# A transformer kernel's first stage: half of the modulation by matmuls with the vectors stationary, in a new load order

## The chip, the cores and the metric

The kernel runs on one core of one Trainium2 chip. The core has a matrix engine (TensorE, called PE in the profile, with its weight loads on a row of their own, PEld), a vector engine (VectorE, DVE), a scalar engine (ScalarE, ACT), GpSimd (POOL) and SyncE (SP), which here only issues transfers. The metric is the time of one execution on the device, in microseconds (us).

## The reference, cut to what matters

The whole computation is two transformer blocks on 512 latent tokens (`x`) and 256 context tokens (`ctx`) of width 1024. Only the start of the first block is touched. There a vector `c` (and another, `c_ctx`) gives a shift and a scale for each of the 1024 features, both sets of tokens are normalized, scaled and shifted with them, and the result goes through the projection `w_in`:

```
mod_x = (silu(c) @ w_mod + b_mod)                # 6 chunks of 1024
mod_c = silu(c_ctx) @ w_mod + b_mod
sh_m, sc_m, ... = split(mod_x, 6)                # chunk 0: shift, chunk 1: scale
csh_m, csc_m, ... = split(mod_c, 6)
hx = rms_norm(x, g_pre_mix) * (1 + sc_m) + sh_m
hc = rms_norm(ctx, g_pre_mix) * (1 + csc_m) + csh_m
... = project(hx, w_in); ... = project(hc, w_in) # 22 units of 128 output columns
```

## The kernel before

Tokens lie along the free dimension and features on the 128 partitions, in KT = 8 tiles of 128 features: `X` is 8 tiles of 128 x 512, `Xc` 8 tiles of 128 x 256. Each engine has one program in a fixed order, written out by hand; engines meet through counting semaphores (`wait_ge`). SyncE issues all loads of this stage in one queue, in program order.

**Modulation.** The first stage needs 16 columns of 128 numbers for each of the two vectors: columns 0 to 7 are the shift, 8 to 15 the scale. Each needs a 128 x 1024 piece of `w_mod`, 512 KB, called a unit here; `MOD_ORDER` gives the order in which the 16 units are loaded (the unit at place x goes to `wraw` for x < 4, otherwise to `mfirst`). Two ways are in use. `modulation(m)` on TensorE takes 8 tiles of the unit as stationary operand and streams the two vectors past them, 2 columns each, into PSUM bank 7; in the profile an f32 matmul stands as two records, so it shows as 16. `first_modulations(m)` on VectorE multiplies the unit, laid out the other way, by the broadcast vectors `crow_t` and sums along the free dimension, one operation for each vector. Before, columns 0 to 5 are done by TensorE (`MOD_ON_PE` = 6) and ten by VectorE (`MOD_ROWS`: 8 to 15, then 6 and 7).

**Norm.** ScalarE squares the tiles of `X` and `Xc` into two buffers (`sqb`), and TensorE sums them over the features with a matmul against `ones` (`squares_total(0)` for `X`, `squares_total(1)` for `Xc`, line 699). A square may overwrite a buffer only when the matmul two before it is done. ScalarE then makes `rstd` and `rstdc` with a logarithm and an exponential.

**H.** When the scale is there (`a_mix`, `a_ctx`), VectorE's `scaled` makes the scaled tiles `tb` (4 buffers). When the shift is there (`m_cols`), ScalarE's `high` writes the rounded half of `H` and VectorE's `low` the rest. `H` (for x) and `Hc` (for ctx) are the moving operands of the projection. The weights of a projection unit are split in the same way, by `split_hi` on ScalarE and `split_lo` on VectorE (`w_lo` counts these).

**Projection.** TensorE runs, for each of 22 units, 24 matmuls of 512 columns on `H` (3 for each of 8 tiles; `latent_part`) and, for the first ten units, 24 of 256 columns on `Hc`, all at line 612. Before, units 0 and 1 run on `H` first, then both on `Hc`; each tile of `H` and `Hc` is waited for by the matmuls of unit 0.

**Order on the engines before.** TensorE: `modulation(0..2)`, `squares_total(0)`, `modulation(3..5)`, `squares_total(1)`, then the projection. VectorE: eight of its ten columns, `a_mix`, four `scaled` tiles, its last two columns, the shift into columns (line 1857), then `split_lo`, `low` and `scaled`. The loads: small tables, the two `crow` vectors, units 0 to 5, `X`, units 6 to 12, `Xc`, units 13 to 15, three small matrices, and the weights of the projection.

Of the kernel before, what the change touches and what calls it, by code (L numbers as in the profile page):

```python
# [22 lines left out]
ALU = mybir.AluOpType  # L23
# [33 lines left out]
        ("freq", 1), ("fb1", 1), ("fb2", 1), ("fb3", 1), ("eps", 1), ("c", 3 * KT)]  # L57
# [65 lines left out]
def build(nc, xT, ctxT, cols, mats, w, rope, rdist, crow, mod_x, mod_w, mod_c, posT, fw, fwout, decay, fwd, inv, out):  # L123
    def sb(name, at, shape, dt=F32):
        return nc.alloc_sbuf_tensor_at(name, shape, dt, offset=BASE + at)

    with ExitStack() as stack:
# [340 lines left out]
        def _(sp):  # L468
# [36 lines left out]

            sp.dma_start(ones[:, :], mats[0]).then_inc(s_small, 16)
# [17 lines left out]
            for i in range(22):  # L524
                load_static("w_in", i)
# [107 lines left out]
        def _(pe):  # L633
# [511 lines left out]
        def _(act):  # L1145
# [61 lines left out]
            for kt in range(2, KT):  # L1207
                square(KT + kt, Xc[:, kt, :], LC)
# [3 lines left out]
            split_hi(act, "w_in", 1)  # L1212
            act.wait_ge(n_acc, 2 * KT)
# [3 lines left out]
            for kt in range(4, KT):  # L1217
                high(0, kt, H[:, 0, kt, :], mod_col(0, kt))
# [523 lines left out]
        def _(dve):  # L1742
# [89 lines left out]
            for m in MOD_ROWS[3:8]:  # L1832
                first_modulations(m)
# [13 lines left out]
            dve.wait_ge(a_md, 2 * KT)  # L1847
# [9 lines left out]
            VE.tensor_tensor(der("mod", 0, 2 * MOD_ON_PE), PS[:, 7, 0:2 * MOD_ON_PE], col("b_mod", 0, 2 * MOD_ON_PE),  # L1857
                             ALU.add).then_inc(m_cols, 1)
# [738 lines left out]
```

## Time and profile before

| | |
|---|---|
| time, median of 3 runs | 1455.22 us (1454.46 to 1457.55) |
| the profiled execution | 1458.64 us, span 1456.8 us |
| busy share over the span | PE 96%, PEld 75%, DVE 62%, ACT 37%, POOL 7% |
| chain that ended last | PE 90%, DVE 6%, ACT 1%, DMA 1% |
| mean granted TensorE clock | 0.986 |

The span runs from the first to the last instruction of the profiled execution, and all times in rows are counted from its start. "Busy" of an engine is the time in which one of its instructions was under way. The granted clock is 1.0 for 2.4 GHz and 0.5 for 1.2 GHz; up to 25.66 us no change of the clock is recorded and the rows say 1.00, whatever the engine really ran at. The first stage, to which the change is confined, takes about the first 70 of the 1457 us.

### The profile page before, as it was taken

How to read it: one execution, taken by the hardware profiler on the slowest of the kernel's cores; microseconds unless marked ns; L12 is line 12 of the kernel's file. 1: busy time of each engine (PE TensorE's matmuls, PEld its weight loads, DVE VectorE, ACT ScalarE, POOL GpSimd, SP SyncE). 2: the span in 40 equal slices, each digit the busy share in tenths (PEclk: the TensorE clock that was granted, in tenths of full speed). 3: DMA queues.
4: the chain of work that ended last, by engine and by line, in shares of the span. 5: the costliest groups of instructions: out<-in, count | busy, mean ns of one | idle time of the engine just before them, and what ended most of it. 6: DMA issues, size and time to landing. Idle time of an engine off the chain costs nothing.

```text
span 1456.8 us, 16583 instructions
## 1 busy us (share of the span) xinstructions
PE 1400.1 (96%) x6118; PEld 1094.1 (75%) x6118; DVE 906.7 (62%) x1221; ACT 534.0 (37%) x750; POOL 105.8 (7%) x117
## 2 busy tenths in 40 slices
PE   7899999999979999999999899999989999999996
PEld 5688887666748888888885387778857888888885
DVE  6745687785186666663235784878548878875222
ACT  3423353554353223223222553433443333333121
POOL 0002630000300000000110030000110000000010
PEclk9899999999989999999999999999999999999998
DMA  9424330122226666664521022220213233233311
GB/s 382 148 95 152 115 106 21 44 87 87 87 102 230 217 214 217 220 233 158 157 83 44 29 87 73 73 101 29 74 57 102 87 101 101 86 112 119 99 59 58
DMA packets 44801, 169.19 MB, mean 116 GB/s; under 512 B 5547, under 2 KB 6123, under 8 KB 43724
## 3 DMA queue, kind: packets, MB, share of 16 engines
q1 hardware_dynamic: 43340, 165.60, 33.4%
q0 software_dynamic: 1408, 2.89, 0.7%
q8 instruction: 33, 0.54, 0.2%
q14 instruction: 20, 0.16, 0.0%
HBM read 163.49 MB, written 2.10 MB: 114 GB/s over the span
## 4 chain that ended last, share of the span: by engine, by line
PE 90%; DVE 6%; ACT 1%; DMA 1%; issue 1%; SPq 0%; POOL 0%; DVEq 0%; ACTq 0%
PE PS L612 73%; PE PS L1012 3%; PE PS L906 2%; PE PS L626 2%; DVE sink L1803 1%; DVE tb L1747 1%; DMA mfirst<-mod_x 1%; PE PS L1125 1%; PE PS L871 1%; DVE H L1747 1%; PE PS L872 1%; PE PS L699 1%; PE PS L894 1%; PE PS L893 1%; PE PS L768 1%
## 5 line engine op out<-in xcount | busy, mean ns | idle before, releaser
L612 PE MATMUL PS<-H,wsp 128*128 128x512 f32 x3504 | 812.1, 392 | 7.1 <-DVE H L1747 3.8
L612 PEld LDWEIGHTS PS<-H,wsp 128*128 128x128 f32 x3504 | 655.9, 188 | 156.2 <-issue 10.2
L601 DVE TENSOR_TENSOR wsp<-wraw,wsp 128x1024 fp32r<-128x1024 f32 (+1 forms) x182 | 236.8, 1302 | 409.4 <-ACT wsp L595 409.0
L595 ACT ACTIVATE wsp<-wraw 128x1024 fp32r<-128x1024 f32 (+1 forms) x182 | 202.7, 1114 | 519.3 <-PE PS L612 508.4
L612 PE MATMUL PS<-hid,wsp 128*128 128x512 f32 x1056 | 240.0, 389 | 0.0
L612 PEld LDWEIGHTS PS<-hid,wsp 128*128 128x128 f32 x1056 | 198.2, 188 | 41.8 <-issue 0.8
L1747 DVE SCALAR_TENSOR_TENSOR cva<-PS,dert,cva 128x441 f32<-128x441 f32 (+2 forms) x176 | 122.3, 695 | 5.5
L1949 DVE CUSTOM_DVE_ANT_0 sink<-mring,crow_t,colt 128x1024 bf16<-128x1024 f32 x56 | 71.7, 1280 | 0.4
L1670 POOL COPY acc<-sqb 128x512 f32<-128x512 f32 x4 | 4.4, 1095 | 784.6 <-ACT sqb L1461 284.1
L1673 POOL TENSOR_TENSOR acc<-acc,sqb 128x512 f32<-128x512 f32 x24 | 41.2, 1718 | 200.4 <-ACT sqb L1648 82.6
L1445 ACT ACTIVATE hid<-hv 128x512 f32 (+1 forms) x22 | 13.9, 632 | 71.3 <-DVE hv L2177 71.3
L1747 DVE SCALAR_TENSOR_TENSOR ca<-cb__147,colt,ca 128x512 f32<-128x512 f32 x40 | 33.8, 845 | 7.3 <-ACT ca L1527 6.5
L626 PE MATMUL PS<-H,wsp 128*128 128x512 f32 x96 | 28.6, 464 | 9.0 <-DVE H L1747 9.0
L2030 DVE TENSOR_REDUCE dert<-PS 128x1 f32<-128x768 f32 x32 | 29.9, 952 | 9.3 <-PE PS L872 9.2
L1627 ACT ACTIVATE sl<-cva,colt 128x512 f32<-128x512 f32 x22 | 16.0, 725 | 51.8 <-DVE cva L1747 51.8
L1693 POOL DMA_DIRECT2D RS<-RU x44 | 22.2, 510 | 173.2 <-ACT RU L1268 137.1
L626 PEld LDWEIGHTS PS<-H,wsp 128*128 128x128 f32 x96 | 21.0, 229 | 17.4 <-issue 9.3
L699 PE MATMUL PS<-sqb,ones 128*128 128x512 f32 (+1 forms) x48 | 26.2, 706 | 6.7 <-ACT sqb L1169 6.7
L1169 ACT ACTIVATE sqb<-X 128x512 f32<-128x512 f32 x32 | 19.9, 627 | 31.2 <-DMA X<-xT 9.4
L612 PEld LDWEIGHTS PS<-Hc,wsp 128*128 128x128 f32 x240 | 30.0, 192 | 0.7
L612 PE MATMUL PS<-Hc,wsp 128*128 128x256 f32 x240 | 30.2, 283 | 0.0
L1012 PE MATMUL PS<-zN,fwdt 128*128 128x512 f32 x64 | 28.8, 592 | 0.0
(278 smaller groups left out, 1320.6 us busy)
## 6 DMA issues: line engine op xcount, KB each, us to landing
mring<-mod_c SPq DMA_DIRECT2D x56, 512.0 KB, 4.6
wraw<-w_ffn_in SPq DMA_DIRECT2D x44, 512.0 KB, 3.4
wraw<-w_up SPq DMA_DIRECT2D x44, 512.0 KB, 3.2
wraw<-w_hy_in SPq DMA_DIRECT2D x24, 512.0 KB, 3.2
wraw<-w_w_in SPq DMA_DIRECT2D x22, 512.0 KB, 3.3
wraw<-w_ffn_out SPq DMA_DIRECT2D x16, 704.0 KB, 4.2
wraw<-w_down SPq DMA_DIRECT2D x16, 704.0 KB, 4.1
mfirst<-mod_x SPq DMA_DIRECT2D x12, 512.0 KB, 16.7
```

The lines of the kernel that those rows point to most:

```text
L595: nc.scalar.activation(wsp[:, o % 2, 0, 0:n], wraw[:, g % RAW, 0:n], ACT.Copy).then_inc(w_hi, 1)
L601: nc.vector.tensor_tensor(wsp[:, o % 2, 1, 0:n], wraw[:, g % RAW, 0:n], wsp[:, o % 2, 0, 0:n].bitcast(F32), ALU.subtract).then_inc(w_lo, 1)
L612: mm = nc.tensor.matmul(psum, wsp[:, o % 2, a, wk * P:(wk + 1) * P], h[:, b, kt, :], start=first and kt == kts[0] and (a, b) == (0, 0), st ...
L626: mm = nc.tensor.matmul(psums[u], wsp[:, (o + u) % 2, a, kt * P:(kt + 1) * P], h[:, b, kt, :], start=kt == 0 and (a, b) == (0, 0), stop=kt ...
L699: nc.tensor.matmul(PS[:, bank, 0:n], ones[:, :], sqb[:, q % 2, 0:n], start=kt == 0, stop=kt == KT - 1).then_inc(n_acc, 1)
L906: nc.tensor.matmul(out_bank(h), V[:, kt, h % 2 * HD:h % 2 * HD + P], p_tile(v), start=kt == 0, stop=kt == 5).then_inc(a_pv, 1)
L1012: mm = nc.tensor.matmul(PS[:, b0 + a, :], fwdt[:, a, mt, f * P:(f + 1) * P], src[:, (a // 2) * 2 + mt, c * 512:(c + 1) * 512], start=mt == ...
L1673: PL.tensor_tensor(acc_of(k), acc_of(k), sqb[:, q % 2, 0:n], ALU.add).then_inc(n_acc, 1)
L1693: ins = pool.dma_start(moved_tile(n)[to:to + HALF, :], RU[of:of + HALF, n % 2, 0:L])
L1747: return VE.scalar_tensor_tensor(out=o, in0=a, scalar=s, in1=b, op0=op0, op1=op1)
L1949: VE.tensor_tensor_reduce((sink_w if m - 16 < MOD_W else sink)[:, :], unit, crow_t[:, which, :], 1.0, bias, ALU.mult, ALU.add, to).then_in ...
L2030: VE.tensor_reduce(der("mx", u), PS[:, b:b + 2, :].rearrange("p a b -> p (a b)")[:, 0:LA], mybir.AxisListType.X, ALU.max).then_inc(a_mx, 1)
```

## The change

The shift (columns 0 to 7) is no longer made column by column. All of it goes to TensorE in another form, `shift_slice(kt)`: slice kt of `w_mod`, 128 inputs by the 1024 shift outputs, is now the moving operand, in two matmuls of 512 columns, and the two vectors' 128 numbers are the stationary one (2 columns wide). Eight slices add up in PSUM, in banks 3 and 4, to two rows of 1024 numbers. ScalarE copies one half of the rows to a tile `shrow`, VectorE the other, and eight small matmuls against a 2 x 2 identity (`id2`) turn them into columns in bank 7. Column 15 of the scale goes to TensorE too, by the old `modulation`; VectorE keeps seven columns, 8 to 14. `MOD_PE` lists TensorE's, in order.

The load order is new: unit 0 goes ahead of the `crow` vectors, `X` comes after four units in place of six, `Xc` after all 16 units and the first two weights of the projection. ScalarE's squares of `Xc` stand behind the first tiles of `H` in place of ahead of them, and TensorE's `squares_total(1)` with them: units 0 and 1 of the projection are interleaved on `H`, in tiles 0 to 3, 4 and 5, and 6 and 7, with `squares_total(1)` ahead of the last part.

```
-MOD_ORDER = (8, 0, 9, 1, 10, 2, 11, 12, 3, 13, 14, 4, 15, 5, 6, 7)
-MOD_ON_PE = 6
-MOD_ROWS = (8, 9, 10, 11, 12, 13, 14, 15, 6, 7)
+MOD_ORDER = (0, 8, 1, 9, 2, 10, 3, 11, 4, 12, 5, 13, 14, 6, 15, 7)
+MOD_PE = (0, 1, 2, 3, 4, 5, 6, 15, 7)
+MOD_ROWS = (8, 9, 10, 11, 12, 13, 14)
...
# SyncE
             sp.dma_start(colt[:, :], cols).then_inc(s_cols, 16)
+            load_first(0)
             for v in range(2):
                 sp.dma_start(crow_t[:, v, :], crow[:, 2 * v]).then_inc(s_crow, 16)
             sp.dma_start(ones[:, :], mats[0]).then_inc(s_small, 16)
-            for x in range(6):
+            for x in range(1, 4):
                 load_first(x)
             for k0 in (0, KT // 2):
                 sp.dma_start(X[:, k0:k0 + KT // 2, :], xT[:, k0:k0 + KT // 2]).then_inc(s_x, 16)
-            for x in range(6, 13):
+            for x in range(4, 16):
                 load_first(x)
+            load_static("w_in", 0)
+            load_static("w_in", 1)
             sp.dma_start(Xc[:, :, :], ctxT).then_inc(s_xc, 16)
-            for x in range(13, 16):
-                load_first(x)
...
# TensorE
             pe.wait_ge(silu_c, 1)
-            for m in range(3):
-                modulation(m)
+            def shift_slice(kt):
+                x = MOD_ORDER.index(kt)
+                first_landed(pe, x)
+                for half in range(2):
+                    mm = nc.tensor.matmul(PS[0:2, 3 + half, :],
+                                          dert[:, DER["silu_c"] + 3 * kt:DER["silu_c"] + 3 * kt + 2],
+                                          first_unit(x)[:, half * 512:(half + 1) * 512],
+                                          start=kt == 0, stop=kt == KT - 1)
+                mm.then_inc(mod_done, 1)
+            for kt in range(2):
+                shift_slice(kt)
             pe.wait_ge(s_small, 16)
             squares_total(0)
-            for m in range(3, MOD_ON_PE):
-                modulation(m)
-            squares_total(1)
+            for kt in range(2, 7):
+                shift_slice(kt)
+            modulation(15)
+            shift_slice(7)
+            pe.wait_ge(m_row, 2)
+            for m in range(KT):
+                mm = nc.tensor.matmul(PS[:, 7, 2 * m:2 * m + 2], shrow[0:2, m * P:(m + 1) * P],
+                                      colt[0:2, COL["id2"]:COL["id2"] + 2], start=True, stop=True)
+            mm.then_inc(mod_done, 1)
...
+            pe.wait_ge(w_lo, ORD["w_in"] + 1)
+            latent_part(0, range(0, 4))
+            pe.wait_ge(w_lo, ORD["w_in"] + 2)
+            latent_part(1, range(0, 4))
+            latent_part(0, range(4, 6))
+            latent_part(1, range(4, 6))
+            squares_total(1)
+            latent_part(0, range(6, KT))
+            latent_part(1, range(6, KT))
...
# ScalarE
-            act.wait_ge(s_xc, 16)
-            for kt in range(2):
-                square(KT + kt, Xc[:, kt, :], LC)
+            act.wait_ge(mod_done, len(MOD_PE))
+            SC.activation(shrow[0:2, 0:512], PS[0:2, 3, :], ACT.Copy).then_inc(m_row, 1)
             split_hi(act, "w_in", 0)
...
# VectorE
-            dve.wait_ge(a_md, 2 * KT)
+            dve.wait_ge(a_md, 2 * len(MOD_ROWS))
+            dve.wait_ge(mod_done, len(MOD_PE) - 1)
+            own(VE.tensor_tensor(der("mod", 30, 2), PS[:, 7, 30:32], col("b_mod", 30, 2), ALU.add))
...
             scaled(0, X, "a_mix", (0, 1, 2, 3))
-            for m in MOD_ROWS[8:]:
-                first_modulations(m)
-            dve.wait_ge(a_md, 2 * (16 - MOD_ON_PE))
-            dve.wait_ge(mod_done, MOD_ON_PE)
...
+            dve.wait_ge(mod_done, len(MOD_PE))
+            VE.tensor_copy(shrow[0:2, 512:D], PS[0:2, 4, :]).then_inc(m_row, 1)
+            dve.wait_ge(mod_done, len(MOD_PE) + 1)
+            VE.tensor_tensor(der("mod", 0, 2 * KT), PS[:, 7, 0:2 * KT], col("b_mod", 0, 2 * KT), ALU.add).then_inc(m_cols, 1)
             split_lo(dve, "w_in", 0)
             dve.wait_ge(m_cols, 1)
-            lows(0, 0, H, lambda kt: mod_col(0, kt), X, "a_mix", range(0, 5))
+            lows(0, 0, H, lambda kt: mod_col(0, kt), X, "a_mix", range(0, 4))
             split_lo(dve, "w_in", 1)
-            lows(0, 0, H, lambda kt: mod_col(0, kt), X, "a_mix", range(5, KT))
+            lows(0, 0, H, lambda kt: mod_col(0, kt), X, "a_mix", range(4, KT))
```

How the instructions stand now, at three places. TensorE from the start of its program to the first sum of squares, the rest of the modulation and the second sum of squares, before (`dert` holds the vectors, `wraw` and `mfirst` the units, `PS` is PSUM; the shape is that of the output, and a count at the end is of equal instructions):

```order
L647 MATMUL PS<-dert,wraw 128x2 x16
L647 MATMUL PS<-dert,mfirst_112 128x2 x8
L699 MATMUL PS<-sqb,ones 128x512 x8
L647 MATMUL PS<-dert,mfirst_115 128x2 x8
L647 MATMUL PS<-dert,mfirst_118 128x2 x8
L647 MATMUL PS<-dert,mfirst_120 128x2 x8
L699 MATMUL PS<-sqb,ones 128x256 x8
```

And after, to the matmuls that make columns of the rows:

```order
L711 MATMUL PS<-wraw,dert 2x512 x4
L702 MATMUL PS<-sqb,ones 128x512 x8
L711 MATMUL PS<-mfirst_112,dert 2x512 x2
L711 MATMUL PS<-mfirst_114,dert 2x512 x2
L711 MATMUL PS<-mfirst_116,dert 2x512 x2
L711 MATMUL PS<-mfirst_118,dert 2x512 x2
L711 MATMUL PS<-mfirst_121,dert 2x512 x2
L650 MATMUL PS<-dert,mfirst_122 128x2 x8
L711 MATMUL PS<-mfirst_123,dert 2x512 x2
L727 MATMUL PS<-colt,shrow 128x2 x8
```

Two slices stand ahead of the first sum of squares and six behind it, and the second sum of squares has left this stretch. TensorE right behind, before (units 0 and 1 of the projection, up to the first other work):

```order
L699 MATMUL PS<-sqb,ones 128x256 x8
L612 MATMUL PS<-H,wsp 128x512 x48
L612 MATMUL PS<-Hc,wsp 128x256 x48
L722 MATMUL PS<-ident,VT 128x128 x6
L639 MATMUL PS<-posb,fwb 64x512
```

And after:

```order
L615 MATMUL PS<-H,wsp 128x512 x36
L702 MATMUL PS<-sqb,ones 128x256 x8
L615 MATMUL PS<-H,wsp 128x512 x12
L615 MATMUL PS<-Hc,wsp 128x256 x48
L742 MATMUL PS<-ident,VT 128x128 x6
```

The second sum of squares now stands behind 36 of the 48 matmuls on `H`. ScalarE in the same place, before (`sqb<-Xc` is a square, `wsp<-wraw` a `split_hi`, `H<-tb` a `high`, `accc` and `rstdc` the norm of the context):

```order
L1169 ACTIVATE sqb<-Xc 128x256 x2
L595 ACTIVATE wsp<-wraw 128x1024
L1169 ACTIVATE sqb<-Xc 128x256 x6
L1174 ACTIVATE H<-tb,dert 128x512 x4
L595 ACTIVATE wsp<-wraw 128x1024
L1214 ACTIVATE accc<-PS,colt 128x256
L1216 ACTIVATE rstdc<-accc 128x256
L1174 ACTIVATE H<-tb,dert 128x512 x4
L1174 ACTIVATE Hc<-tb,dert 128x256 x8
```

And after:

```order
L1229 ACTIVATE shrow<-PS 2x512
L598 ACTIVATE wsp<-wraw 128x1024
L1199 ACTIVATE H<-tb,dert 128x512 x4
L598 ACTIVATE wsp<-wraw 128x1024
L1199 ACTIVATE H<-tb,dert 128x512 x2
L1194 ACTIVATE sqb<-Xc 128x256 x2
L1199 ACTIVATE H<-tb,dert 128x512 x2
L1194 ACTIVATE sqb<-Xc 128x256 x6
L1245 ACTIVATE accc<-PS,colt 128x256
L1247 ACTIVATE rstdc<-accc 128x256
L1199 ACTIVATE Hc<-tb,dert 128x256 x8
```

All squares of `Xc` and the norm `rstdc` now come behind the `high` of six or eight tiles of `H`.

## Rows read from the trace of the kernel before

**Rows 1.** Windows: us, busy by engine (instructions), granted clock, DMA share, GB/s.

```profile
15.00:20.00 5.00, 5.00 (x25) 5.00 (x25) 3.20 (x11) 0.00 (x0) 0.00 (x0) 1.00 1.00 414
...
35.00:40.00 5.00, 2.92 (x14) 2.01 (x14) 4.86 (x11) 1.65 (x3) 0.00 (x0) 0.59 1.03 370
```

**Rows 2.** VectorE's timeline: start, length, line, op, names, shapes, count [idle before].

```profile
17.09 0.58 DVE L1827 TENSOR_SCALAR dert<-dert 128x8 f32<-128x8 f32 x3
17.71 0.63 DVE L1829 TENSOR_SCALAR dert<-dert,colt 128x8 f32<-128x8 f32 x4
21.44 1.28 DVE L1803 CUSTOM_DVE_ANT_0 sink<-mfirst,crow_t,colt 128x1024 bf16<-128x1024 f32 x1 [3.09 <-DMA mfirst<-mod_x]
...
35.16 0.37 DVE L1747 SCALAR_TENSOR_TENSOR dert<-dert,colt 128x8 f32<-128x8 f32 x2
35.56 2.74 DVE L1747 SCALAR_TENSOR_TENSOR tb<-X,dert,rstd 128x512 f32<-128x512 f32 x4
...
43.64 0.17 DVE L1857 TENSOR_TENSOR dert<-PS,colt 128x12 f32<-128x12 f32 x1
...
44.86 1.41 DVE L1747 SCALAR_TENSOR_TENSOR H<-tb,dert,H 128x512 fp32r<-128x512 f32 x2
...
50.82 1.22 DVE L601 TENSOR_TENSOR wsp<-wraw,wsp 128x1024 fp32r<-128x1024 f32 x1
...
53.94 1.67 DVE L1747 SCALAR_TENSOR_TENSOR tb<-Xc,dert,rstdc 128x256 f32<-128x256 f32 x4
...
55.85 0.88 DVE L1747 SCALAR_TENSOR_TENSOR Hc<-tb,dert,Hc 128x256 fp32r<-128x256 f32 x2
...
60.73 0.38 DVE L1870 MEMSET V<- 128x384 f32 x1
```

**Rows 3.** TensorE's timeline, the same columns.

```profile
20.93 9.71 PE L699 MATMUL PS<-sqb,ones 128*128 128x512 f32 x16 [0.38 <-ACT sqb L1169]
30.48 5.42 PE L647 MATMUL PS<-dert,mfirst 128*128 128x2 f32 x48
...
52.76 9.37 PE L612 MATMUL PS<-H,wsp 128*128 128x512 f32 x33 [1.50 <-DVE H L1747]
61.97 5.92 PE L612 MATMUL PS<-Hc,wsp 128*128 128x256 f32 x48
67.72 0.82 PE L722 MATMUL PS<-ident,VT 128*128 128x128 f32 x6
...
69.47 5.74 PE L612 MATMUL PS<-H,wsp 128*128 128x512 f32 x24
```

**Rows 4.** Windows from the first matmul on H, columns as in the first group.

```profile
45.75:52.76 7.01, 4.52 (x16) 2.48 (x16) 7.01 (x11) 5.05 (x9) 0.00 (x0) 1.00 0.23 75
52.76:61.97 9.21, 9.21 (x34) 7.43 (x34) 8.28 (x20) 3.75 (x8) 0.00 (x0) 0.81 0.17 57
...
67.72:150.00 82.28, 82.28 (x471) 70.31 (x470) 45.83 (x67) 26.29 (x38) 10.31 (x21) 1.00 0.40 127
```

**Rows 5.** ScalarE's timeline around the norms.

```profile
20.16 1.15 ACT L1169 ACTIVATE sqb<-X 128x512 f32<-128x512 f32 x2 [9.45 <-DMA X<-xT]
...
47.26 0.45 ACT L1214 ACTIVATE accc<-PS,colt 128x256 f32<-128x256 f32 x1
47.74 0.42 ACT L1216 ACTIVATE rstdc<-accc 128x256 f32<-128x256 f32 x1
```

**Rows 6.** TensorE's timeline at a later stage: f32 matmuls of 512 columns back to back.

```profile
789.71 1.88 PE L1012 MATMUL PS<-HP,fwdt 128*128 128x512 f32 x4
791.43 1.88 PE L1012 MATMUL PS<-HM,fwdt 128*128 128x512 f32 x4
```

**Rows 7.** VectorE's copy out of PSUM, 768 columns.

```profile
80.43 0.95 DVE L1966 COPY V<-PS 128x768 f32<-128x768 f32 x1
```

**Rows 8.** TensorE's weight loads at the last squares of Xc.

```profile
43.22 0.30 PEld L699 LDWEIGHTS PS<-sqb,ones 128*128 128x128 f32 x2 [0.41 <-ACT sqb L1169]
...
43.72 0.30 PEld L699 LDWEIGHTS PS<-sqb,ones 128*128 128x128 f32 x2 [0.20 <-ACT sqb L1169]
```

More of the change, by code:

```diff
@@ L56 @@
         ("dec_p", 8), ("key_pos", 4), ("sel", 1),
-        ("freq", 1), ("fb1", 1), ("fb2", 1), ("fb3", 1), ("eps", 1), ("c", 3 * KT)]
+        ("freq", 1), ("fb1", 1), ("fb2", 1), ("fb3", 1), ("eps", 1), ("c", 3 * KT), ("id2", 2)]
 COL = {}
@@ L205, in build @@
         PB = sb("PB", o_t, [P, 6, L])
+        shrow = sb("shrow", o_r + 40 * K, [2, D])
         mfirst = [sb(f"mfirst{i}", o_h + 4 * K * i, [P, U1]) for i in range(8)] + \
@@ L322, in build @@
         o_ev = sem("o_ev")
+        m_row = sem("m_row")
         k_abs, k_sum, k_inv = sem("k_abs"), sem("k_sum"), sem("k_inv")
@@ L479, in load_static @@
                         m = MOD_ORDER[ordinal]
-                        if m < MOD_ON_PE:
-                            sp.wait_ge(mod_done, m + 1)
+                        if m in MOD_PE:
+                            sp.wait_ge(mod_done, MOD_PE.index(m) + 1)
                         else:
@@ L493, in load_loop @@
                         load(name, i, (START[name] + first + u) % RAW, w[name][i * RAW + (first + u)])
-            sp.dma_start(colt[:, :], cols).then_inc(s_cols, 16)
-            for v in range(2):
-                sp.dma_start(crow_t[:, v, :], crow[:, 2 * v]).then_inc(s_crow, 16)
             def load_first(x):
@@ L504, in load_first @@
                     sp.dma_start(mfirst[x - RAW][:, :], mod_x[x - RAW]).then_inc(mfirst_on[x - RAW], 16)
+            sp.dma_start(colt[:, :], cols).then_inc(s_cols, 16)
+            load_first(0)
+            for v in range(2):
+                sp.dma_start(crow_t[:, v, :], crow[:, 2 * v]).then_inc(s_crow, 16)
             sp.dma_start(ones[:, :], mats[0]).then_inc(s_small, 16)
-            for x in range(6):
+            for x in range(1, 4):
                 load_first(x)
@@ L524, in _ @@
             for i in range(22):
-                load_static("w_in", i)
+                if i >= 2:
+                    load_static("w_in", i)
                 if i in (2, 3):
@@ L772, in key_states, with latent_part @@
                 mm.then_inc(g_st, 1)
-            def latent_part(n):
-                return split_matmuls(pe, ORD["w_in"] + n, PS[:, n % 2, :], H, range(KT), 0, True, True,
+            def latent_part(n, kts=range(KT)):
+                return split_matmuls(pe, ORD["w_in"] + n, PS[:, n % 2, :], H, kts, 0, kts[0] == 0, kts[-1] == KT - 1,
                                      (n_h, 0) if n == 0 else None)
+            pe.wait_ge(w_lo, ORD["w_in"] + 1)
[7 more added lines that the diff above has]
+            latent_part(1, range(6, KT))
             for n in range(22):
@@ L782, in _ @@
                     pe.wait_ge(q_ev, n - 1)
-                if n != 1:
                     mm = latent_part(n)
-                if n == 0:
-                    pe.wait_ge(w_lo, ORD["w_in"] + 2)
-                    latent_part(1)
                 if n < NCTX:
@@ L1202, in _ @@
             SC.activation(der("gam", 0, 8), der("lg_p", 0, 8), ACT.Exp, scale=float(P)).then_inc(r_kd, 1)
-            act.wait_ge(s_xc, 16)
-            for kt in range(2):
-                square(KT + kt, Xc[:, kt, :], LC)
+            act.wait_ge(mod_done, len(MOD_PE))
+            SC.activation(shrow[0:2, 0:512], PS[0:2, 3, :], ACT.Copy).then_inc(m_row, 1)
             split_hi(act, "w_in", 0)
-            for kt in range(2, KT):
-                square(KT + kt, Xc[:, kt, :], LC)
             act.wait_ge(m_cols, 1)
@@ L1212, in _ @@
             split_hi(act, "w_in", 1)
+            for kt in range(4, 6):
+                high(0, kt, H[:, 0, kt, :], mod_col(0, kt))
+            act.wait_ge(s_xc, 16)
+            for kt in range(2):
+                square(KT + kt, Xc[:, kt, :], LC)
+            for kt in range(6, KT):
+                high(0, kt, H[:, 0, kt, :], mod_col(0, kt))
+            for kt in range(2, KT):
+                square(KT + kt, Xc[:, kt, :], LC)
             act.wait_ge(n_acc, 2 * KT)
@@ L1216, in _ @@
             SC.activation(rstdc[:, :], accc[:, :], ACT.Exp, scale=-0.5).then_inc(n_rs, 1)
-            for kt in range(4, KT):
-                high(0, kt, H[:, 0, kt, :], mod_col(0, kt))
             for kt in range(KT):
@@ L1831, in _ @@
             ins.then_inc(m_arg, 1)
-            for m in MOD_ROWS[3:8]:
+            for m in MOD_ROWS[3:]:
                 first_modulations(m)
@@ L2543 @@
     rows_a = rows_of(a["w_mod"][0])
-    first = np.stack([mod1[m] if m < MOD_ON_PE else rows_a[m] for m in MOD_ORDER])
+    by_input = np.stack([mod1[m].reshape(P, KT, P) for m in range(KT)], 2).transpose(1, 0, 2, 3).reshape(KT, P, D)
+    first = np.stack([by_input[m] if m < KT else mod1[m] if m in MOD_PE else rows_a[m] for m in MOD_ORDER])
     weights = dict(
@@ L2572 @@
         eps=np.full((P, 1), EPS, np.float32),
-        c=np.stack([columns(a["c"][0]), columns(a["c_ctx"]), columns(a["c_2"][0])], 2).reshape(P, -1))
+        c=np.stack([columns(a["c"][0]), columns(a["c_ctx"]), columns(a["c_2"][0])], 2).reshape(P, -1), id2=np.eye(P, 2))
     cols = np.concatenate([parts[name] for name, _ in COLS], 1).astype(np.float32)
```

2 lines of the change are left out of this document (removed).

## The prediction

> **What bounds the kernel now.** I read the windows over the first stage first, then each engine's timeline there, then windows again behind it. The windows show the transfers full at 414 GB/s from 15 to 20 us and still full at 35 to 40 [rows 1]: a unit of 512 KB takes 524288 / 414 = 1.27 us, and what is loaded when goes by the order of the queue. VectorE's timeline shows it waiting for a unit until 21.44 and then working without a gap [rows 2]: five columns of the modulation to 35.16 (2.74 each), the gains and four scaled tiles, two more columns, then at 43.64 the shift, `split_lo` and, at 44.86, the first `low`. TensorE hangs on it: in 45.75 to 52.76 it is busy 4.52 of 7.01 us [rows 4], and at 52.76 the last wait is for VectorE's H [rows 3]. From 52.76 it has work all the time: 33 matmuls on H, 48 on Hc from 61.97 to 67.72, and then 82.28 busy of 82.28 us to 150 [rows 3, 4]. So a later or earlier 67.72, the end of units 0 and 1, moves the end of the kernel by as much. The place where VectorE's chain meets TensorE is 44.86, and I split the sum there: before, 22.86 us lie between 44.86 and 67.72.
>
> **The change, front half: when does the first `low` start?** VectorE loses three columns, 3 x 2.74 = 8.2 us. Its new floor: `X` comes after four units in place of six, so the first unit behind `X` that VectorE wants (place 5, before place 6) lands one unit earlier, at 21.44 - 1.27 = 20.2. Five columns (10 to 14) are 13.7, and the small operations that fell into its idle time (17.09 to 18.34, 1.2 [rows 2]) now stand behind the first of these: 35.1. But now it waits for TensorE, twice.
>
> TensorE: two slices go ahead of `X`, unseen. `X` was there at 20.16 [rows 5] and now is at 20.16 - 2.54 = 17.6; the squares and their sum took from there to 30.48 [rows 3], 10.3 us, so they end at 27.9. A slice is two f32 matmuls of 512 columns, four passes. Those of a later stage, back to back at full clock, start every 1.72 us for four passes [rows 6], with 128 stationary columns in place of 2; I find no row where fewer stationary columns made one shorter and take 1.72. Five slices (2 to 6) end at 36.5. Column 15 by the old way takes a third of 5.42 [rows 3], 1.8: 38.3. Slice 7: 40.0. Their loads, full rate assumed, land before each is wanted (the last some ten units after 20.2, about 33.5), so TensorE is the bound here, not the transfers.
>
> VectorE gets column 15 at 38.3: an addition (0.2), gains and four scaled tiles (35.16 to 38.30, 3.1 [rows 2]) end at 41.6. Then its half of the rows' copy: 512 columns from PSUM, where 768 took 0.95 [rows 7], by columns an estimate of 0.65 (ScalarE's half runs beside the scaled tiles): 42.2. The eight small matmuls are as many as one old column has, 1.8, or twice that at half clock: 44.1. Addition and `split_lo`, 43.64 to 44.86, are 1.2 [rows 2]: the first `low` starts at 45.4, **0.5 us later** than before, although VectorE has 8.2 us less to do. TensorE's six slices (10.3 us) have come in place of three columns (5.42), and copy and columns stand on the path.
>
> **Back half: 44.86 to 67.72.** Before, TensorE summed the context's squares in VectorE's shadow, ahead of H, and `rstdc` was there at 48.2 [rows 5], long before VectorE wanted it at 53.94. Now that sum stands behind 36 of the 48 matmuls on H, and everything for Hc stands behind the sum. Step by step from the first `low`: seven `low` and `scaled` at 0.66 (nine of them lie between 44.86 and 50.82 [rows 2]) and the second `split_lo`, 1.13, make 5.8 to the release of unit 1. Then 24 matmuls on H without a wait at 5.74 per 24 [rows 3]: 5.7, and 0.1 to start. The eight squares: two are ready, 0.86 (half a slice's passes, half as wide: 0.43 each); six go round between ScalarE and TensorE, 0.50 each by the last two at full clock [rows 8]: 3.9 together. Logarithm and exponential 0.9 [rows 5]. Four scaled tiles and `centre`, 53.94 to 55.85, 1.9 [rows 2]; the last twelve matmuls on H (2.9) hide behind these. VectorE's twelve operations to the last Hc tile, 55.85 to 60.73, 4.9. That tile's three matmuls of unit 0, 0.4, and unit 1's 24 on Hc, half of 5.92 [rows 3], 2.9. The sum is 26.5 against 22.86: **3.7 us more**. The interleaving does fill TensorE's gap before the last H tiles; what is late next is Hc.
>
> The clock: the 22.86 hold one fall. After the piecemeal stretch (4.52 of 7.01 busy) the granted clock is 0.81 over 52.76 to 61.97 [rows 4], and 33 matmuls take 9.37 where 33 x 0.239 would be 7.9 [rows 3]: 1.5 us. My 26.5 has none, but Hc is now fed piecemeal (three matmuls of 0.12 each 0.8 us for 4.9 us). No fall costs 0, one costs 1.5, a second at the start of H another 1.5. I take 1.0, near the row, since the thin stretch is 4.9 us and that one was 7.0.
>
> Moves with one answer: ScalarE's squares behind `high` are ready before TensorE comes to them; the two `w_in` weights ahead of `Xc` land at about 36, wanted after 40; `Xc` lands at 39, wanted at 49. SyncE's new waits (`mod_done` 1, `a_md` 2) are over when it comes there, so nothing queued behind them is held. These cost nothing; were `Xc` 10 us late, it would cost what is missing.
>
> **Sum.** 0.5 + 3.7 + 1.0 = 5.2 us more. The profiled execution took 1458.64, so its like would take 1463.8; the median of the runs lies 3.4 lower, 1455.22, and gives **1460.4**.
>
> **Rivals.** (a) The slices run at half clock. From 30.48 TensorE did nothing but 2-column matmuls with full weights, busy all the while, and the clock fell in 35 to 40 (0.59 [rows 1]). If matmuls that use 2 of 128 stationary columns let it fall in the same way, 5.4 us after the squares, then of the work up to 40.0 the last 6.7 take twice as long and the small ones 1.8 more: 8.5, together 13.7 more, **1468.9**. For it: nearly all of the array does nothing. Against it: 512 columns stream, as in the squares, under which the clock held. The Trainium skill (TensorE: Matmul & The Clock Gate, Part 4) says that transposes, though matmuls, do not count as a busy TensorE in the same way; extended to these slices that is case (a), and no row of before shows a matmul of this shape.
> (b) The slices raise the clock before the squares come: these then take 8 x 0.9, paced by ScalarE, in place of 9.55, 2.3 less; VectorE's floor of 35.1 still lies under the 36.0 that results. **1458.1**. Against it: slices 0 and 1 are short and leave TensorE idle until 17.6.
> (c) Not slower: TensorE is fed throughout. The place is the first Hc tile; it decides whether that is written before TensorE has done the 48 matmuls on H. Then the back half is 22.86 less the idle 2.5 and the fall's 1.5, plus 3.4 for the squares, 22.3; with the front's 0.5, **1455.1**. For it: the interleaving is made for that. Against it: twelve matmuls (2.9) cover the sum's end, but logarithm, scaled tiles, `centre` and the first tile need 3.2, and every later tile comes only each 0.8.
>
> **How the numbers follow.** The forecast has 0.58, (a) 0.15, (b) 0.12, (c) 0.15. About 0.2%, 2.9 us, is what a measurement can tell here. Most of (a) and of the forecast lies beyond it; (b), at 2.9, is split, and so is (c): a third of it is faster, where (b)'s gain joins it. Faster 0.06, within 0.16, slower 0.78. The range takes the forecast with its bounds (no fall and quicker squares 1457.5, two falls 1463.4), (b), and reaches to (a); it leaves out (c) and the top of (a): 1456.5 to 1469.5.
>
> **What would show it.** Right: `squares_total(1)` near 57 to 61, VectorE's first scaled tile of `Xc` past 61 (before 53.94), gaps of TensorE between the matmuls on Hc, and their end near 72 or 73 (before 67.72). Front: the slices' passes 0.43 apart, column 15 near 38, the first `low` near 45.4. Wrong: passes 0.86 apart and clock 0.5 in 33 to 45 speak for (a); the first sum of squares done before 26 for (b); matmuls on Hc without gaps, ending before 68, for (c). If VectorE's first `low` came before 43, the front half would be mis-sized, and the forecast would fall with it.

## The result, and the profile after

The changed kernel takes 1467.04 us in the median of six runs (1464.40 to 1467.75); the kernel before, run beside it, takes 1457.25 (1454.46 to 1460.54). The ratio of after to before is 1.0055 with a 95% interval of 1.0044 to 1.0066: slower by about 8.0 us (6.4 to 9.6). The forecast was 1460.4, with slower the likeliest.

The profiled execution took 1467.19 us, 8.55 more than that of before. The head of its page, the span and the busy time of each engine:

```profile
span 1465.4 us, 16508 instructions
...
PE 1406.9 (96%) x6086; PEld 1085.7 (74%) x6086; DVE 900.3 (61%) x1211; ACT 534.7 (36%) x751; POOL 105.1 (7%) x117
```

VectorE's busy time falls by 6.4 us (906.7 on the page of before) and the kernel is slower all the same. TensorE's timeline of the first stage after (start, length, line, operation, tiles, shape, count [idle before <- what ended it]):

```profile
18.84 10.00 PE L702 MATMUL PS<-sqb,ones 128*128 128x512 f32 x16 [3.42 <-ACT sqb L1194]
28.77 8.74 PE L711 MATMUL PS<-mfirst,dert 128*2 128x512 f32 x20
37.44 1.95 PE L650 MATMUL PS<-dert,mfirst 128*128 128x2 f32 x16
39.32 1.88 PE L711 MATMUL PS<-mfirst,dert 128*2 128x512 f32 x4
43.48 2.56 PE L727 MATMUL PS<-colt,shrow 2*128 2x2 f32 x16 [2.28 <-DVE shrow L1885]
48.19 4.51 PE L615 MATMUL PS<-H,wsp 128*128 128x512 f32 x12 [2.15 <-DVE H L1776]
53.20 5.74 PE L615 MATMUL PS<-H,wsp 128*128 128x512 f32 x24 [0.51 <-DVE wsp L604]
58.78 4.64 PE L702 MATMUL PS<-sqb,ones 128*128 128x256 f32 x16
63.07 3.08 PE L615 MATMUL PS<-H,wsp 128*128 128x512 f32 x12
66.96 1.72 PE L615 MATMUL PS<-Hc,wsp 128*128 128x256 f32 x9 [0.81 <-DVE Hc L1776]
68.85 0.62 PE L615 MATMUL PS<-Hc,wsp 128*128 128x256 f32 x3 [0.17 <-DVE Hc L1776]
...
70.43 4.29 PE L615 MATMUL PS<-Hc,wsp 128*128 128x256 f32 x33 [0.17 <-DVE Hc L1776]
74.55 0.82 PE L742 MATMUL PS<-ident,VT 128*128 128x128 f32 x6
```

The last row marks the end of units 0 and 1: 74.55, where [rows 3] had 67.72. So 6.83 of the 8.55 us are lost in the first stage. VectorE's timeline after:

```profile
39.50 0.16 DVE L1878 TENSOR_TENSOR dert<-PS,colt 128x2 f32<-128x2 f32 x1 [4.26 <-PE PS L650]
...
42.75 0.67 DVE L1885 COPY shrow<-PS 2x512 f32<-2x512 f32 x1
...
46.07 0.17 DVE L1887 TENSOR_TENSOR dert<-PS,colt 128x16 f32<-128x16 f32 x1 [2.65 <-PE PS L727]
...
47.29 1.41 DVE L1776 SCALAR_TENSOR_TENSOR H<-tb,dert,H 128x512 fp32r<-128x512 f32 x2
...
64.42 1.67 DVE L1776 SCALAR_TENSOR_TENSOR tb<-Xc,dert,rstdc 128x256 f32<-128x256 f32 x4 [7.96 <-ACT rstdc L1247]
...
66.33 0.88 DVE L1776 SCALAR_TENSOR_TENSOR Hc<-tb,dert,Hc 128x256 fp32r<-128x256 f32 x2
```

The brackets are the story: VectorE, which had no wait there before [rows 2], now waits 4.26 us for column 15, 2.65 for the small matmuls, and 7.96 for `rstdc`. The first `low` stands at 47.29 (44.86 before): 2.4 us of the loss lie ahead of it and 4.4 behind. ScalarE's timeline after, at the first square of `X` and at the context's norm:

```profile
18.07 1.15 ACT L1194 ACTIVATE sqb<-X 128x512 f32<-128x512 f32 x2 [5.24 <-DMA X<-xT]
...
63.46 0.47 ACT L1245 ACTIVATE accc<-PS,colt 128x256 f32<-128x256 f32 x1 [0.79 <-PE PS L702]
63.97 0.42 ACT L1247 ACTIVATE rstdc<-accc 128x256 f32<-128x256 f32 x1
```

The norm starts only when the sum of the context's squares ends, at about 63.4; before it started at 47.26 [rows 5]. Windows of after (us, busy by engine and count for PE, PEld, DVE, ACT and POOL, granted clock, DMA share, GB/s):

```profile
24.30:44.63 20.33, 18.05 (x61) 6.09 (x60) 14.19 (x25) 5.59 (x10) 0.00 (x0) 1.00 1.03 394
44.63:45.00 0.37, 0.37 (x4) 0.37 (x4) 0.00 (x0) 0.00 (x0) 0.00 (x0) 0.50 0.26 100
45.00:50.00 5.00, 2.85 (x9) 2.45 (x10) 3.93 (x7) 3.72 (x6) 0.00 (x0) 0.50 0.32 103
...
66.96:74.55 7.59, 6.94 (x48) 6.11 (x49) 5.81 (x13) 3.96 (x7) 0.00 (x0) 1.00 0.00 0
74.55:150.00 75.45, 75.45 (x432) 64.29 (x431) 42.68 (x62) 24.35 (x35) 8.26 (x16) 1.00 0.40 129
372.00:376.00 4.00, 4.00 (x13) 3.11 (x12) 0.93 (x1) 0.64 (x2) 1.82 (x1) 0.57 0.78 257
```

The slices ran at full clock (first row), and so did the matmuls on `Hc` that were fed piece by piece (fourth). TensorE is busy for all of 74.55 to 150, as in [rows 4], so the stage's loss is carried to the end. The last row accounts for the other 1.7 us: a stretch at 0.57, 13 matmul records in 4.00 us, and 4.00 x 0.43 is 1.7. The same stretch of before has the clock at 1.00. This one came and went: the profiles of two experiments on the changed kernel show it (after e3's and e5's edits), those of the others don't. Four profiles have one like it between 228 and 238 us, two on each kernel (e2 and e8, e3 and e4), so such a stretch is no mark of the change. What sets it was not found.

### The profile page after: what moved, and what is told of

Read it like the earlier page. It is cut to its first block, busy times and chain, and to the rows that moved or that the text cites. A ratio compares the mean times of both kernels' runs of the same rounds, so it can differ in the third digit from the quotient of the medians.

```text
span 1465.4 us, 16508 instructions
## 1 busy us (share of the span) xinstructions
PE 1406.9 (96%) x6086; PEld 1085.7 (74%) x6086; DVE 900.3 (61%) x1211; ACT 534.7 (36%) x751; POOL 105.1 (7%) x117
## 4 chain that ended last, share of the span: by engine, by line
PE 91%; DVE 5%; ACT 1%; DMA 1%; issue 1%; SPq 0%; POOL 0%; DVEq 0%; ACTq 0%
PE PS L615 72%; PE PS L1037 3%; PE PS L931 2%; PE PS L629 2%; PE PS L702 2%; DVE tb L1776 1%; PE PS L1150 1%; DMA X<-xT 1%; PE PS L896 1%; PE PS L897 1%; PE PS L919 1%; PE PS L918 1%; PE PS L788 1%; DVE H L1776 1%; PE PS L711 1%; PE PS L842 1%
## 5 line engine op out<-in xcount | busy, mean ns | idle before, releaser
L1199 ACT ACTIVATE H<-tb,dert 128x512 fp32r<-128x512 f32 x32 | 22.4, 720 | 20.3 <-DVE tb L1776 16.8
```

The costliest lines, as they stand in the source:

```text
L1199: SC.activation(dst, tb[:, (k * KT + kt) % 4, 0:n], ACT.Identity, bias=shift).then_inc(n_hi, 1)
```

## The experiments

Four theories were to be told apart: that the late sum of squares costs the back half (the forecast); that TensorE's work sets the front half, and the clock it runs at decides the loss (rivals (a) and (b)); that the interleaving alone is a gain that the late sum spends (rival (c)); and, since the time of a run can move anywhere in 1457 us, that the loss isn't in this stage at all. The half slices (e5) have one run; beside the other experiments the kernel before had medians of 1458.1 to 1458.4, beside the changed kernel 1457.25. The three columns of times and the span behind the stage are each of one profiled execution.

| kernel | first `low` | end of units 0 and 1 | between | span behind that end | ratio to before (95%) |
|---|---|---|---|---|---|
| before | 44.86 | 67.72 | 22.86 | 1389.1 | 1 |
| after | 47.29 | 74.55 | 27.26 | 1390.9 | 1.0055 (1.0044 to 1.0066) |
| e1: before, late squares | 45.30 | 72.55 | 27.25 | 1388.5 | 1.0044 (1.0030 to 1.0057) |
| e2: before, interleaved | 45.35 | 65.31 | 19.96 | 1389.6 | 0.9989 (0.9980 to 0.9998) |
| e3: after, early squares | 48.80 | 68.75 | 19.95 | 1392.6 | 1.0012 (1.0003 to 1.0021) |
| e4: after, clock raised early | 43.02 | 70.52 | 27.50 | 1389.6 | 1.0032 (1.0020 to 1.0045) |
| e5: after, half slices | 43.87 | 71.18 | 27.31 | 1390.4 | one run |
| e6: after, ScalarE copies | 43.67 | 70.91 | 27.24 | 1389.0 | 1.0039 (1.0026 to 1.0051) |
| e7: after, three edits together | 46.99 | 66.95 | 19.96 | 1388.4 | 1.0003 (0.9990 to 1.0016) |
| e8: before, interleaved, new loads | 46.63 | 66.61 | 19.98 | 1389.9 | 0.9995 (0.9986 to 1.0004) |
| e9: before, squares first | 44.23 | 64.22 | 19.99 | 1389.5 | 0.9977 (0.9967 to 0.9987) |

The column "between" takes three values: 22.9 before, about 27.3 wherever the sum of the context's squares stands behind 36 matmuls on H, about 20.0 wherever units 0 and 1 are interleaved and it doesn't. The span behind the stage stays within 1388 and 1393 whatever the stage does. The ratios, which are of all runs, follow the stage's end to within 2.5 us (widest in e6: the end is 3.2 later, the ratio makes 5.7 of it); that settles the last theory. e3, whose profile has both half-clock stretches of the section on the result, has the longest span behind the stage.

**e1. The late squares alone, on the kernel before.** Columns and loads stay as they were; only the interleaving comes, with the sum of the context's squares (TensorE) and the squares (ScalarE) at their new place.

```
# TensorE
-            squares_total(1)
...
+            latent_part(0, range(4, 6))
+            latent_part(1, range(4, 6))
+            squares_total(1)
+            latent_part(0, range(6, KT))
+            latent_part(1, range(6, KT))
...
# ScalarE
+            for kt in range(4, 6):
+                high(0, kt, H[:, 0, kt, :], mod_col(0, kt))
             act.wait_ge(s_xc, 16)
             for kt in range(2):
                 square(KT + kt, Xc[:, kt, :], LC)
```

> The kernel before with the back half of the change alone: its squares of Xc and their sum stand behind the first tiles of H and units 0 and 1 are interleaved; loads and modulation are those of before. Theory (Hc is late because the sum of the context's squares is late): the first low starts where it did, 44.9 us, VectorE waits some 8 us for rstdc, and units 0 and 1 end at 44.9 + 27.3 = 72.2 (before 67.7), so the kernel is 4 to 5 us slower, ratio 1.003. Rival (the interleaving fills TensorE's gap and pays for the late sum; the change's loss lies in the front half alone): end at 67 to 68, ratio 1.000.

1464.33 us, ratio 1.0044. TensorE's and VectorE's timelines of this kernel:

```profile
56.77 4.64 PE L699 MATMUL PS<-sqb,ones 128*128 128x256 f32 x16
...
72.55 0.82 PE L721 MATMUL PS<-ident,VT 128*128 128x128 f32 x6
```

```profile
62.41 1.67 DVE L1753 SCALAR_TENSOR_TENSOR tb<-Xc,dert,rstdc 128x256 f32<-128x256 f32 x4 [7.93 <-ACT rstdc L1224]
```

The front half is that of before (45.30), and the back half is after's, with after's wait: 27.25 and 7.93. The back half needs nothing of the new modulation to lose its 4.4 us.

**e2. The interleaving alone, on the kernel before.** As e1, but `squares_total(1)` and the squares of `Xc` stay ahead of H.

```
+            latent_part(0, range(4, 6))
+            latent_part(1, range(4, 6))
+            latent_part(0, range(6, KT))
+            latent_part(1, range(6, KT))
```

> The kernel before with the interleaving of units 0 and 1 alone, the sum of the context's squares left where it was. Theory: first low at 44.9; unit 1 starts at 44.9 + 5.8 in place of after 52.8; 36 matmuls on H follow without a wait, Hc is ready by 60.8, and units 0 and 1 end at 65.4 to 66: 2 us faster than before, ratio 0.9986. Rival (Hc is fed too slowly for it in any case): end at 67.5 or later, no change.

1455.72 us, ratio 0.9989: slightly faster. TensorE's timeline:

```profile
51.26 8.46 PE L612 MATMUL PS<-H,wsp 128*128 128x512 f32 x36 [0.83 <-DVE wsp L601]
59.56 5.91 PE L612 MATMUL PS<-Hc,wsp 128*128 128x256 f32 x48
65.31 0.82 PE L722 MATMUL PS<-ident,VT 128*128 128x128 f32 x6
```

From 51.26 there is no gap, and 48 matmuls on Hc pass in one piece. The interleaving gains 2.9 us (22.86 to 19.96), and the late sum costs 7.3 on top of it (19.96 to 27.25): together the 4.4. A window of this kernel:

```profile
51.26:59.56 8.30, 8.30 (x36) 6.87 (x37) 8.26 (x19) 3.78 (x8) 0.00 (x0) 1.00 0.21 63
```

About half of the 2.9 is the clock: 36 matmuls take 8.46 us at 1.00, where before 33 took 9.37 at 0.81 [rows 4], 1.5 more than at full clock. That the interleaving is what keeps the clock up there isn't shown by itself.

**e3. The changed kernel with the sum put ahead of H again.** It stands right behind slice 7, and so ahead of the small matmuls.

```
             shift_slice(7)
+            squares_total(1)
             pe.wait_ge(m_row, 2)
...
-            squares_total(1)
```

> The changed kernel with the context's squares taken out of the stretch on H: ScalarE squares them ahead of its weight splits, TensorE sums them right behind slice 7, ahead of the small matmuls. Theory (late Hc is the back half's loss): the first low comes about 1 us later than in the changed kernel (48.3), but units 0 and 1 end 20 to 21 later, near 69: 5 to 6 us faster than the changed kernel, 1 us slower than before, ratio 1.001. Rival (Hc's own pace is the limit, wherever the sum stands): end at 74 or later, ratio 1.005 as the changed kernel.

1460.22 us, ratio 1.0012. TensorE's timeline:

```profile
40.85 4.75 PE L702 MATMUL PS<-sqb,ones 128*128 128x256 f32 x16
45.53 2.01 PE L728 MATMUL PS<-colt,shrow 2*128 2x2 f32 x16
...
63.00 5.92 PE L615 MATMUL PS<-Hc,wsp 128*128 128x256 f32 x48
```

The rows were ready and the small matmuls wait for the sum: 45.53 where they began at 43.48. The first `low` is 1.5 us later (48.80), the back half 7.3 shorter. 5.8 of the stage's 6.83 us are won back by this move alone. Set beside e2, this kernel also prices the front half: the two have the sum ahead of H and the interleaving in common and differ in modulation and loads. The new modulation with its loads brings the first `low` 3.45 us later (48.80 against 45.35) and the ratio from 0.9989 to 1.0012, 3.4 us.

**e4. The clock raised ahead of the squares.** Three more matmuls of a slice's shape behind slice 1, into a bank not yet in use.

```
-            for kt in range(2):
-                shift_slice(kt)
+            shift_slice(0)
+            shift_slice(1, 3)
...
+                for _ in range(again):
+                    mm = nc.tensor.matmul(PS[0:2, 0, :], ..., start=True, stop=True)
```

> The changed kernel with three more matmuls of 512 columns behind slice 1, into a bank nobody reads, so that TensorE works until the squares of X come. Theory (the first sum of squares runs its first passes at half clock, 0.85 apart, and TensorE's order is what the front waits for): the clock is up when the squares start, they take 7.3 in place of 9.9, and everything to the end of units 0 and 1 moves forward by 2 to 2.5: 72 in place of 74.6, ratio to before 1.004. Rival (these narrow matmuls, 2 stationary columns, do not raise the clock): passes stay 0.85 apart, nothing moves, ratio 1.0055.

1462.51 us, ratio 1.0032. TensorE's timeline, and windows of the same kernel:

```profile
17.69 7.50 PE L702 MATMUL PS<-sqb,ones 128*128 128x512 f32 x16 [0.85 <-ACT sqb L1197]
```

```profile
10.00:15.00 5.00, 4.31 (x7) 0.77 (x8) 4.78 (x7) 1.58 (x4) 0.00 (x0) 0.68 1.03 430
15.00:20.00 5.00, 4.15 (x9) 1.15 (x8) 0.82 (x3) 2.10 (x4) 0.00 (x0) 0.98 1.01 406
```

The squares take 7.50 in place of 10.00. `X` itself came 1.15 us sooner in this profile (first square at 16.92), so not all of the 4.27 us at the first `low` is the edit's: from the first square to the end of the sum 8.19 in place of 10.70, 2.5 us, and 0.6 for the small matmuls, which now run at full clock. Rival (b)'s price of 2.3 was right. Its premise, that the two slices alone bring the clock up, did not come in after: there the passes of the squares (a pass is one of the two records of a matmul) stay 0.85 apart up to 24.1. It is not false of every execution: in e7's profile slice 1 is at full clock ahead of the three further matmuls, and in e6's, which has none of them, the squares begin at full clock and lose it. Here the clock rose at 15.23, while the three were running. Both profiles with them (e4, e7) have all squares at full clock, and none of the four without (after, e3, e5, e6); the ratio's interval just touches that of after.

**e5. Half of slices 2 to 7:** one matmul of 512 columns each in place of two, so half of the shift numbers lack six of their eight terms.

```
-                for half in range(2):
+                for half in range(2 if kt < 2 else 1):
```

> The changed kernel without the second of the two matmuls of slices 2 to 7, so 512 of the 1024 shift numbers are left wrong: six matmuls of 0.86 us less on TensorE, 5.2 in all. Theory (TensorE's slices set the front half, down to VectorE's floor near 35.2): VectorE's wait for column 15 shrinks from 4.3 to under 0.5 us, the first low moves from 47.3 to about 43, and the end of units 0 and 1 from 74.6 to about 70.3. Rival (VectorE's own work or the loads set it): first low within 0.5 of 47.3.

1463.4 us, one run. VectorE's timeline:

```profile
35.06 0.16 DVE L1878 TENSOR_TENSOR dert<-PS,colt 128x2 f32<-128x2 f32 x1
```

The addition behind column 15 has no wait in front of it any more: this is VectorE's own floor, and the forecast had 35.1 for it. So with full slices it is TensorE that holds VectorE back, by the 4.26 us of after's row (3.2 by the forecast's 38.3). TensorE has 5.1 us less to do, and the first `low` is 3.4 earlier. What is missing is slice 7's 0.9, which hides behind VectorE's scaled tiles, and 1.0 of the small matmuls, which took 3.57 at half clock here.

**e6. ScalarE copies both halves of the rows,** so VectorE's copy no longer stands behind its scaled tiles; the columns go to a free bank.

```
             SC.activation(shrow[0:2, 0:512], PS[0:2, 3, :], ACT.Copy).then_inc(m_row, 1)
+            SC.activation(shrow[0:2, 512:D], PS[0:2, 4, :], ACT.Copy).then_inc(m_row, 1)
...
-            VE.tensor_copy(shrow[0:2, 512:D], PS[0:2, 4, :]).then_inc(m_row, 1)
```

> The changed kernel with both halves of the two rows copied by ScalarE, so that the copy no longer queues behind VectorE's four scaled tiles; the small matmuls then write bank 1. Theory (the rows' way to columns is on the path: TensorE idles 2.3 us for VectorE's copy): the small matmuls start near 42.5 in place of 43.5 and, with the clock still up, take 1.9 in place of 2.6; the first low comes 1 to 1.7 us earlier, ratio to before 1.0045. Rival (VectorE is bound by its scaled tiles there): no change, 1.0055.

1463.95 us, ratio 1.0039. TensorE's timeline:

```profile
40.47 1.94 PE L727 MATMUL PS<-colt,shrow 2*128 2x2 f32 x16 [1.15 <-ACT shrow L1230]
```

The small matmuls wait 1.15 for ScalarE where they waited 2.28 for VectorE, and run at full clock. From the end of slice 7 to the first `low` it is 4.35 in place of 6.09: the edit is worth 1.7 us. The first `low` came 3.6 earlier, but `X` was 0.95 earlier and the squares 0.94 shorter in this profile, which the edit doesn't touch; by the ratio alone e6 can't be told from after. The squares were shorter by the clock, though the work ahead of them is that of after: it is up until 18.41 (their first two passes are 0.51 apart, then 0.83), and then this window follows:

```profile
18.41:21.82 3.41, 3.41 (x6) 1.25 (x4) 2.12 (x3) 1.26 (x2) 0.00 (x0) 0.50 1.03 410
```

**e7. The edits of e3, e4 and e6 together.**

```
+            shift_slice(1, 3)
...
             shift_slice(7)
+            squares_total(1)
...
+            SC.activation(shrow[0:2, 512:D], PS[0:2, 4, :], ACT.Copy).then_inc(m_row, 1)
```

> The changed kernel with the three edits tried singly: the clock raised ahead of the squares of X, both copies on ScalarE, and the context's squares summed right behind slice 7. Theory (front and back half add up): first low near 45.5 to 46, end of units 0 and 1 near 66, 1.5 to 2 us faster than before, ratio 0.999; no better than the interleaving alone on the kernel before, since TensorE's front still holds 10 us of slices and 4 us of squares. Rival (the mends overlap): end near 69, ratio 1.001.

1457.80 us, ratio 1.0003 (0.9990 to 1.0016): no difference from before that can be told, and the interval holds the theory's 0.999 as well as the rival's 1.001. TensorE's timeline:

```profile
11.27 1.88 PE L711 MATMUL PS<-wraw,dert 128*2 128x512 f32 x4 [1.89 <-DMA wraw<-w_mod_a]
...
40.32 3.54 PE L702 MATMUL PS<-sqb,ones 128*128 128x256 f32 x12 [0.43 <-ACT sqb L1197]
43.79 1.94 PE L731 MATMUL PS<-colt,shrow 2*128 2x2 f32 x16
```

The sum again stands in front of the small matmuls; what the other two edits won, it takes. With all three edits the new modulation still brings H later than the old one: 46.99 against 44.86 in before and 45.35 in e2. The first row is slice 1, at full clock ahead of the three further matmuls.

**e8. Before, interleaved, with another load order:** nine units in place of six ahead of `X`, the other seven ahead of `Xc`, and VectorE's ten columns in one piece.

```
-            for x in range(6):
+            for x in range(9):
                 load_first(x)
...
-            for m in MOD_ROWS[3:8]:
+            for m in MOD_ROWS[3:]:
```

> The kernel before with the interleaving and a load order in which VectorE does not run dry: X after nine units, Xc after all 16, and VectorE doing its ten columns in one go before the scaled tiles. Theory (the front of before is VectorE's ten columns plus its wait of 3.1 us for X): no wait of over 1 us on VectorE up to the first low, which comes at 42 in place of 44.9; units 0 and 1 end at 62.5 to 63.5, 4 to 5 us faster than before, ratio 0.997. Rival (the later X or Xc takes the place of the wait: squares on TensorE end too late): first low near 45, ratio 0.9985 as with the interleaving alone.

1458.23 us, ratio 0.9995 (0.9986 to 1.0004): no gain; the rival held in kind, the sum of the context's squares ends too late. VectorE's timeline, TensorE's, and a window:

```profile
46.63 1.42 DVE L1749 SCALAR_TENSOR_TENSOR H<-tb,dert,H 128x512 fp32r<-128x512 f32 x2 [3.12 <-ACT H L1176]
```

```profile
39.95 6.71 PE L697 MATMUL PS<-sqb,ones 128*128 128x256 f32 x16
```

```profile
40.00:45.00 5.00, 5.00 (x13) 3.10 (x13) 3.51 (x6) 2.02 (x5) 0.00 (x0) 0.50 0.99 374
```

VectorE was ready at 43.5 and waited 3.12 us for ScalarE's half of H, which stood behind the squares of `Xc`; these went at the pace of a sum at half clock, one each 0.86 us, behind three 2-column modulations.

**e9. As e8, with the squares of Xc ahead of the last column and of `split_hi`.**

```
-            for m in range(3):
+            for m in range(4):
                 modulation(m)
...
-            for m in range(3, MOD_ON_PE):
-                modulation(m)
+            modulation(4)
             squares_total(1)
+            modulation(5)
...
# ScalarE
-            split_hi(act, "w_in", 0)
             for kt in range(2, KT):
                 square(KT + kt, Xc[:, kt, :], LC)
+            split_hi(act, "w_in", 0)
```

> The run before this one (interleaving, X after nine units, Xc after all 16) once more, with TensorE's column 3 put ahead of the squares of X, the context's squares ahead of column 5, and ScalarE's first weight split behind all of these squares. Theory (there the first low, ready to go at 43.5, waited 3.1 us for ScalarE, which stood behind context squares summed at half clock, 0.86 apart): now the context's squares are summed right after the squares of X, at full clock, and are done near 40 to 41; VectorE has no wait over 1.5 us, the first low comes at 43.5, units 0 and 1 end near 63.8, ratio to before 0.997 to 0.998. Rival (the clock falls ahead of these squares all the same, or column 5 comes too late): first low at 45 or later, ratio 0.999.

1455.06 us against 1458.17, ratio 0.9977 (0.9967 to 0.9987): 3.4 us faster than before, and so faster than after too. TensorE's timeline:

```profile
36.47 4.75 PE L697 MATMUL PS<-sqb,ones 128*128 128x256 f32 x16 [0.35 <-ACT sqb L1171]
41.06 1.84 PE L645 MATMUL PS<-dert,mfirst 128*128 128x2 f32 x16
...
58.47 5.92 PE L610 MATMUL PS<-Hc,wsp 128*128 128x256 f32 x48
64.22 0.82 PE L720 MATMUL PS<-ident,VT 128*128 128x128 f32 x6
```

With one 2-column modulation in place of three between the two sums, the second runs at full clock (4.75 in place of 6.71), ScalarE is free for H, and the stage ends at 64.22, 3.5 us before that of the kernel before. Which of the two moves, TensorE's or ScalarE's, is worth what was not told apart.

## Why the prediction was right, point by point

**The place and the sign.** The stage's end moved by 6.83 us where the sum said 5.2, and TensorE is busy without a gap behind it, so it arrives at the end. Profile against profile, 1463.8 was forecast and 1467.19 came, 3.4 more: 1.6 is the stage, and 1.7 is the half-clock stretch at 372 us, which no term had. By the medians it is 6.6; 2.0 of this is the kernel before itself, whose median was 1455.22 in three runs and 1457.25 in six, and after the 1.6 and the 1.7 another 1.3 is left that no row places.

**The range held by luck.** 1467.04 lies above the upper bound that the forecast gave its own mechanism, 1463.4; the range takes it in only because it reached towards rival (a), and (a) did not come. These bounds are wrong besides: two falls of the clock are 3.0 in place of the 1.0 in the sum, so 1462.4, and 1457.5 asks for squares 1.9 quicker than 3.9, where eight at the forecast's 0.43 take 3.4.

**The front half was the term that was mis-sized:** 0.5 forecast, 2.4 measured. Its steps, in order: `X` at 18.07 (17.6 forecast); the sum of squares ends 10.7 later (10.3); five slices 8.7 (8.6); column 15 1.9 (1.8); addition, gains and scaled tiles, from there to the copy, 3.4 (3.3); copy to small matmuls 0.7 (0.65); small matmuls to the addition 2.6 (1.8); addition and `split_lo` 1.2 (1.2). So the mechanism held at each step: TensorE's slices set the pace (e5), and copy and columns stand on the path (e6). Short were `X`'s landing and the squares, 0.9 together, and the small matmuls, 0.8: the clock went down at 44.63, under them. These 0.9 lie within what `X`'s landing and the clock under the squares change from one execution to the next (e4, e6). The forecast had named twice 1.8 as their bound and taken the lower end; e5 measured the bound, 3.57.

**The back half was right in sum, 4.4 for 4.7, by terms that offset each other.** From the first `low`: 5.9 to unit 1 (5.8 forecast), 5.6 for 24 matmuls (5.8), 4.3 for the squares (3.9: 1.20 for a pair), 1.35 to the first scaled tile (0.9: ScalarE starts 0.4 behind the sum), 1.9 (1.9), and 8.2 to the end (8.2). That is 27.26 where 26.5 was worked out. The clock's 1.0 wasn't needed: the granted clock is 1.00 in 66.96 to 74.55, gaps and all. It was low at 45 to 50 (0.50), where VectorE sets the pace, and cost little there.

**Rival (a) fell.** The slices' passes are 0.43 apart (20 records in 8.67 us) and the granted clock is 1.00 from 24.30 to 44.63. Part 4 of "TensorE: Matmul & The Clock Gate" in the Trainium skill says of transposes that they don't count like other matmuls; no run here bears out carrying that over to matmuls that use 2 of 128 stationary columns. **Rival (b)** had the price right (2.5 measured by e4, 2.3 forecast). It did not come in after; its effect came whole in the two profiles with three further matmuls (e4, e7) and for a part in one without (e6, 0.94), so whether two slices do it differs from execution to execution. **Rival (c)** did not come, but its mechanism is real: TensorE is fed throughout when the sum is elsewhere (e2, e3, e7 to e9), worth 2.9 us in e2. What spoke against it, that the twelve matmuls don't cover the norm's chain, is what the 0.81 us gap at 66.96 and the three of 0.17 show.

**What the forecast missed beyond the sizes:** that the gain of the interleaving and the loss by the late sum are separate edits, 2.9 and 7.3. It summed them in one line.

## What to carry to other kernels

Where a reduction feeds a norm that feeds the next matmuls, it belongs where its consumer still has other work: before, the eight matmuls lay beside VectorE's last columns, and `rstdc` was there before VectorE wanted it; behind 36 matmuls on H the same eight cost 7.3 us. Work taken from the engine that looks overloaded helps only as far as the next wait: VectorE lost three columns (8.2 us of work) and stood still 4.3 and 2.7 us for the engine that had taken them. When a change bundles edits, run each alone before judging the bundle: one part of this one was a gain.

## What the runs showed of the hardware that was not expected

- A matmul of 512 moving columns with 2 stationary ones takes as long as one with 128: 20 records in 8.67 us, 0.43 each, as in [rows 6].
- With seven such matmuls ahead of the squares (e4) the granted clock is 0.98 over 15 to 20 us, and the squares run at full speed; with four (after) their passes show half speed to 24.1. With four in e6 they begin at full speed, and the clock is 0.50 over 18.41 to 21.82.
- 2-column matmuls kept TensorE busy from 10.17 to 20.5 us in before (for 15 to 20 see [rows 1]), and the first squares behind them still ran at half speed, 0.85 between passes. In e8 three 2-column modulations stood ahead of the second sum, and it ran at 0.50, though TensorE was busy for all of those 5 us; in e9, with one of them there, it ran at full speed.
- Ahead of the first recorded change the profile says 1.00 while the passes show half speed: in after about 0.85 apart from 18.84 to 24.1.
- The landing of `X`, by the first square that waits for it, moved between 16.92 (e4) and 18.27 (e3) in six profiles of the same load order, 1.4 us that no edit explains.
